# Hybrid decoder layer: waits of the output projection by chunk, second-norm reads shared by two engines, another order around the last transposes, last tile in halves

**Profiler page.** The page is one execution under the profiler, slowest core; times in us unless marked ns, Lnnn a source line. Parts: engine busy times, 40 slices in busy tenths (PEclk is TensorE's granted clock), DMA queues, the critical chain, the costliest instruction groups (busy, mean ns, idle before and its releaser), DMA issues.

```text
span 1098.1 us, 21686 instructions; the slowest of 8 cores (1087.8 to 1098.1 us)
## 1 busy us (share of the span) xinstructions
PE 1014.7 (92%) x7648; PEld 546.4 (50%) x7648; DVE 622.2 (57%) x952; ACT 577.1 (53%) x778; POOL 243.4 (22%) x288
## 2 busy tenths in 40 slices
PE   0489999989899999999899979999999999999998
PEld 0445555434567666666544534444444444444443
DVE  1457434677453323323143549995698649875985
ACT  3367343444799999999636544440244204421430
POOL 1124456523000000340000013431133202320330
PEclk9899999999899999999689989999999999999999
DMA  8955437302011110477500013421043203320315
GB/s 239 289 149 151 78 70 125 67 12 39 1 22 22 21 16 17 108 168 161 154 2 1 1 43 93 96 39 20 21 115 58 39 1 77 78 39 1 77 72 235
DMA packets 34936, 82.74 MB, mean 75 GB/s; under 512 B 19472, under 2 KB 19472, under 8 KB 32400
## 3 DMA queue, kind: packets, MB, share of 16 engines
q1 hardware_dynamic: 29504, 55.13, 16.8%
q0 software_dynamic: 5328, 26.23, 14.7%
HBM read 94.99 MB, written 8.39 MB: 94 GB/s over the span
## 4 chain that ended last, share of the span: by engine, by line
PE 78%; DVE 9%; issue 5%; DMA 4%; ACT 3%; SPq 0%; DVEq 0%; ACTq 0%
PE psum L582 66%; PE psum L751 7%; DVE arena L1184 4%; DMA arena<-w_ada 4%; DVE arena L938 3%; PE psum L605 2%; PE psum L626 1%; PE psum L790 1%; ACT arena L914 1%; ACT arena L838 1%; DVE arena L1143 1%; ACT arena L865 1%; DVE arena L1015 0%; PE psum L693 0%; ACT arena L897 0%
## 5 line engine op out<-in xcount | busy, mean ns | idle before, releaser
L582 PE MATMUL psum<-arena 128*128 128x512 bf16 (+9 forms) x4640 | 904.3, 345 | 63.4 <-DVE arena L987 41.4
L582 PEld LDWEIGHTS psum<-arena 128*128 128x128 bf16 (+3 forms) x4640 | 391.7, 99 | 468.1 <-issue 95.5
L897 ACT ACTIVATE arena<-psum 128x1024 bf16<-128x1024 f32 x272 | 252.8, 1082 | 11.2 <-PE psum L582 10.2
L1184 DVE SCALAR_TENSOR_TENSOR arena<-psum,arena 128x1023 f32<-128x1023 f32 (+1 forms) x176 | 224.5, 1280 | 44.5 <-ACT arena L930 34.1
L938 DVE TENSOR_TENSOR arena<-psum,arena 128x1024 f32<-128x1024 f32 (+7 forms) x253 | 174.0, 703 | 128.1 <-PE psum L582 111.3
L576 POOL TENSOR_TENSOR arena<-arena 128x1024 bf16<-128x1024 f32 x44 | 107.9, 2452 | 466.7 <-ACT arena L900 256.2
L930 ACT ACTIVATE arena<-psum,arena 128x1024 f32<-128x1024 f32 x88 | 105.7, 1201 | 78.5 <-PE psum L582 60.7
L751 PEld LDWEIGHTS psum<-arena 128*128 128x128 bf16 x2176 | 100.0, 100 | 52.7 <-issue 19.2
L751 PE MATMUL psum<-arena 128*128 128x65 bf16 x2176 | 113.9, 196 | 7.4 <-DVE arena L938 6.1
L929 ACT ACTIVATE arena<-psum 128x2 f32<-128x2 f32 x44 | 7.5, 171 | 190.6 <-PE psum L582 185.4
L1143 DVE RECIPROCAL arena<-psum 128x4 f32<-128x4 f32 x64 | 11.7, 182 | 150.7 <-PE psum L751 150.6
(11 more groups left out here) (88 smaller groups left out, 388.5 us busy)
## 6 DMA issues: line engine op xcount, KB each, us to landing
arena<-x SPq DMA_DIRECT2D x32, 512.0 KB, 15.0
arena<-w_up POOLq DMA_DIRECT2D x22, 512.0 KB, 5.2
arena<-w_down SPq DMA_DIRECT2D x22, 512.0 KB, 3.7
arena<-w_ada SPq DMA_DIRECT2D x4, 2048.0 KB, 31.4
arena<-w_ada POOLq DMA_DIRECT2D x8, 1024.0 KB, 9.9
out<-arena SPq DMA_DIRECT2D x16, 512.0 KB, 2.7
arena<-w_in POOLq DMA_DIRECT2D x6, 1024.0 KB, 11.1
arena<-w_out SPq DMA_DIRECT2D x8, 512.0 KB, 4.1
```

The lines of the kernel that those rows point to most:

```text
L582: return e.matmul(out, lhsT=lhsT, rhs=rhs, start=start, stop=stop)
L897: e.activation(out=pt[n % NPT], in_=psum[:, ((n + 2) % 3) * 1024:((n + 2) % 3) * 1024 + 1024], func=AF.Exp).then_inc(p_sb, 1)
L1184: return e.scalar_tensor_tensor(out=cbuf[:, c_lo:c_hi], in0=src, scalar=cw[:, q_, ch:ch + 1], in1=cbuf[:, c_lo:c_hi], op0=ALU.mult, op1=AL ...
```

**Timings so far.**

| | us |
|---|---|
| time, median of 3 runs | 1099.3 (1099.28 to 1102.51) |
| profiled execution, its own time | 1099.7 |
| its span in the profile, slowest core | 1098.1 (cores: 1087.8 to 1098.1) |
| TensorE busy | 1014.7 (92%) |
| VectorE busy | 622.2 (57%) |
| ScalarE busy | 577.1 (53%) |
| GpSimd busy | 243.4 (22%) |
| share of TensorE in the chain that ended last | 78% |
| share of VectorE in it | 9% |

**Computes.**

```python
...
    o = jnp.concatenate([to_bhtd(o_moba).reshape(b, t, MOBA_WIDTH),
                         to_bhtd(o_fox).reshape(b, t, FOX_WIDTH)], axis=-1)
    x = x + gt1 * (o @ w_out)

    hn = rms_norm(x, g_ffn) * (1.0 + sc2) + sh2
    u = hn @ w_up
    u_pad = jnp.pad(u, ((0, 0), (CONV_WIDTH - 1, 0), (0, 0)))
    u = sum(conv_w[i] * u_pad[:, i:i + t] for i in range(CONV_WIDTH)) + conv_b
    a, val = jnp.split(u, 2, axis=-1)
    x = x + gt2 * ((jax.nn.silu(a) * val) @ w_down)
...
```

**Modification.** Four parts. TensorE waits for the transposed attention output by chunk, ahead of every fourth projection tile, and not for all of it before the first; it waits for the last read of attention's output bank ahead of tile 3, whose buffer holds that bank. Of each pair of column blocks in a `tr` entry ScalarE reads the first and VectorE the second, with a semaphore each. The last four `tr` entries are spread among the entries of FFN units 0 and 1, and a unit waits only for the half of the rows that it reads. The last tile of the last down projection is computed, added and stored in two halves of 512 columns.

```diff
-    RING += [("up", pos[(0, 0)], 0), ("up", pos[(0, 0)], 1)] + [("tr", 3, kp) for kp in range(4)]
+
+    assert UNITS[0] == (0, 0) and UNITS[1] == (1, 0)
+    RING += [("up", 0, 0), ("up", 0, 1), ("tr", 3, 0), ("tr", 3, 1), ("up", 1, 0), ("tr", 3, 2), ("up", 1, 1), ("tr", 3, 3)]
...
-            done_units = UNITS[1:12]
+            done_units = UNITS[2:12]
...
-        for i in range(NT):
+        for i in range(NT - 1):
             e.wait_ge(y_sb, 48 + i + 1)
             e.dma_start(out=out_t[i], in_=x1[:, i, :]).then_inc(out_done, 16)
-        e.wait_ge(out_done, 16 * NT)
+        for cb in range(2):
+
+            e.wait_ge(y_sb, 64 + cb)
+            e.dma_start(out=out_t[NT - 1][:, cb * 512:(cb + 1) * 512], in_=x1[:, NT - 1, cb * 512:(cb + 1) * 512]
+                        ).then_inc(out_done, 16)
+        e.wait_ge(out_done, 16 * (NT + 1))
...
         e.wait_ge(wout_sb, 8)
-        for c in range(4):
-            for q_ in range(2):
-                e.wait_ge(oT_in[q_][c], 64)
         for u in RING:
...
             if u[0] == "yo":
                 i = u[1]
+                if i % 4 == 0:
+
+                    for q_ in range(2):
+                        e.wait_ge(oT_in[q_][i // 4], 64)
+                if i == 3:
+
+                    e.wait_ge(o_sb, 64)
...
-                e.wait_ge(hnT_sb, 16 if uc == 0 else 32)
+                e.wait_ge(h2A_sb, 8 * half + 8)
+                e.wait_ge(h2D_sb, 8 * half + 8)
...
-                for ml, m in enumerate(GM[g]):
-                    if i % 8 == 0:
+                halves = (g, i) == (len(GSZ) - 1, NT - 1)
+                for (ml, cb) in ([(ml, cb) for cb in range(2) for ml in range(gs)] if halves else
+                                 [(ml, cb) for ml in range(gs) for cb in range(2)]):
+                    m = GM[g][ml]
+                    if i % 8 == 0 and cb == 0:
                         e.wait_ge(hT_sb, pos[(m, i // 8)] + 1)
...
+                    if halves and ml == gs - 1 and cb == 0:
+                        last.then_inc(yd_ps, 1)
                 last.then_inc(yd_ps, 1)
...
                 e.wait_ge(tr_ps, 32 + 4 * g + kp + 1)
-                for k in (2 * kp, 2 * kp + 1):
-                    e.activation(out=hn2T[:, k, g * 512:(g + 1) * 512], in_=ring_buf(u)[:, (k % 2) * 512:(k % 2) * 512 + 512],
-                                 func=AF.Identity, bias=ab2[:, 8 + k:9 + k], scale=ab2[:, k:k + 1]).then_inc(hnT_sb, 1)
+                e.activation(out=hn2T[:, k, g * 512:(g + 1) * 512], in_=ring_buf(u)[:, 0:512], func=AF.Identity,
+                             bias=ab2[:, 8 + k:9 + k], scale=ab2[:, k:k + 1]).then_inc(h2A_sb, 1)
...
+            elif u[0] == "tr":
+                g, kp = u[1], u[2]
+                k = 2 * kp + 1
...
+                e.wait_ge(tr_ps, 32 + 4 * g + kp + 1)
+                e.tensor_scalar(out=hn2T[:, k, g * 512:(g + 1) * 512], in0=buf[:, 512:1024], scalar1=ab2[:, k:k + 1],
+                                scalar2=ab2[:, 8 + k:9 + k], op0=ALU.mult, op1=ALU.add).then_inc(h2D_sb, 1)
...
-                tt(x1[:, i, :], buf, x1[:, i, :], ALU.add).then_inc(y_sb, 1)
+                if (g, i) == (len(GSZ) - 1, NT - 1):
+                    for cb in range(2):
+                        half = slice(cb * 512, (cb + 1) * 512)
+                        e.wait_ge(yd_ps, 64 + cb)
+                        tt(x1[:, i, half], buf[:, half], x1[:, i, half], ALU.add).then_inc(y_sb, 1)
+                else:
+                    tt(x1[:, i, :], buf, x1[:, i, :], ALU.add).then_inc(y_sb, 1)
```

More of the change, by code:

```diff
@@ L360, in build_program @@
     ss_sb, sd_sb, rstd_sb, xn_sb = S("ss_sb"), S("sd_sb"), S("rstd_sb"), S("xn_sb")
-    tr_ps, hA_sb, hD_sb, hnT_sb = S("tr_ps"), S("hA_sb"), S("hD_sb"), S("hnT_sb")
+    tr_ps, hA_sb, hD_sb = S("tr_ps"), S("hA_sb"), S("hD_sb")
     pads, pj_ps, tab_sb = S("pads"), S("pj_ps"), S("tab_sb")
@@ L375, in build_program @@
     wout_sb = S("wout_sb")
-    yo_ps, x1_sb = S("yo_ps"), S("x1_sb")
+    yo_ps, x1_sb, h2A_sb, h2D_sb = S("yo_ps"), S("x1_sb"), S("h2A_sb"), S("h2D_sb")
     u_ps, c2_sb, tap_sb, c0_sb = S("u_ps"), S("c2_sb"), S("tap_sb"), S("c0_sb")
@@ L763, in ring_free @@
                 elif v[0] == "tr":
-                    e.wait_ge(hnT_sb, 8 * v[1] + 2 * v[2] + 2)
+                    e.wait_ge(h2A_sb, 4 * v[1] + v[2] + 1)
+                    e.wait_ge(h2D_sb, 4 * v[1] + v[2] + 1)
                 elif v[0] == "up":
@@ L809, in pe_program @@
                     e.wait_ge(wdn_sb, GM[g][-1] + 1)
-                for ml, m in enumerate(GM[g]):
-                    if i % 8 == 0:
+                halves = (g, i) == (len(GSZ) - 1, NT - 1)
[3 more added lines that the diff above has]
+                    if i % 8 == 0 and cb == 0:
                         e.wait_ge(hT_sb, pos[(m, i // 8)] + 1)
-                    for cb in range(2):
-                        last = mm(buf[:, cb * 512:(cb + 1) * 512], hT[:, m % NHT, i * 128:(i + 1) * 128],
-                                  wdnb[:, ml, cb * 512:(cb + 1) * 512], ml == 0, ml == gs - 1)
+                    last = mm(buf[:, cb * 512:(cb + 1) * 512], hT[:, m % NHT, i * 128:(i + 1) * 128],
+                              wdnb[:, ml, cb * 512:(cb + 1) * 512], ml == 0, ml == gs - 1)
+                    if halves and ml == gs - 1 and cb == 0:
+                        last.then_inc(yd_ps, 1)
                 last.then_inc(yd_ps, 1)
@@ L909, in act_program @@
                 g, kp = u[1], u[2]
+                k = 2 * kp
                 if g == 0 and kp == 0:
                     e.wait_ge(ab_sb, 9)
+                    for c in range(4):
+                        for q_ in range(2):
+                            e.wait_ge(oT_in[q_][c], 64)
                 e.wait_ge(tr_ps, 32 + 4 * g + kp + 1)
-                for k in (2 * kp, 2 * kp + 1):
-                    e.activation(out=hn2T[:, k, g * 512:(g + 1) * 512], in_=ring_buf(u)[:, (k % 2) * 512:(k % 2) * 512 + 512],
-                                 func=AF.Identity, bias=ab2[:, 8 + k:9 + k], scale=ab2[:, k:k + 1]).then_inc(hnT_sb, 1)
+                e.activation(out=hn2T[:, k, g * 512:(g + 1) * 512], in_=ring_buf(u)[:, 0:512], func=AF.Identity,
+                             bias=ab2[:, 8 + k:9 + k], scale=ab2[:, k:k + 1]).then_inc(h2A_sb, 1)
             elif u[0] == "up":
@@ L1176, in dve_program @@
                     norm_scale(i)
+            elif u[0] == "tr":
+                g, kp = u[1], u[2]
+                k = 2 * kp + 1
+                if g == 0 and kp == 0:
+                    e.wait_ge(ab_sb, 9)
+                    for c in range(4):
+                        for q_ in range(2):
+                            e.wait_ge(oT_in[q_][c], 64)
+                e.wait_ge(tr_ps, 32 + 4 * g + kp + 1)
+                e.tensor_scalar(out=hn2T[:, k, g * 512:(g + 1) * 512], in0=buf[:, 512:1024], scalar1=ab2[:, k:k + 1],
+                                scalar2=ab2[:, 8 + k:9 + k], op0=ALU.mult, op1=ALU.add).then_inc(h2D_sb, 1)
             elif u[0] == "up":
```

**Estimate beforehand.** The prediction took TensorE to set the time around the change, with a VectorE-bound stretch later. Its terms, 3.5 + 2.0 + 2.2 + 0.7 = 8.4 us less, gave 1090.9 us, range 1087.5 to 1094.5.

**Effect.** Faster: a run takes 0.95% less time than it did.

The changed kernel takes 1089.74 us (median of 5 runs, 1087.9 to 1090.33). Its ratio to the kernel before is 0.9905, 95% interval 0.9888 to 0.9921: about 10.4 us of 1099.3, where the prediction had 8.4. Of the five runs of the kernel before that it was set beside, four took 1099.28 to 1102.51 us; the fifth, 1126.64, fell into a slower state of the chip and is left out of the ratio.

A forecast was written before the change was run, and what follows sets the result against it.

The forecast's parts named there:

- the clock was already low at the end of attention, so I count nothing for it: At the projection's start: the clock was low before TensorE's idle stretch, so removing the wait gains nothing through the clock.
- The forecast of 3.5 us for this term: Ahead of the output projection: waiting by chunk removes nearly all of TensorE's 3.57 us wait for the last transposing DMA.
- The returns from transposes: Three returns from transposes to projection: VectorE takes the second piece, TensorE restarts one read earlier, 0.65 us each, 2.0 us.
- The last transposes: Around FFN units 0 to 2: unit 1 fills TensorE's gap, about 4 us idle comes later; 2.2 us gained.
- The way to slower: Ahead of the VectorE-bound stretch: 16 new reads, about 10 us, join the path, reordering gains nothing; 1105 us; slower 0.02.
- The stretch bound by VectorE: Behind unit 3's first part, VectorE busy 78.45 of 82 us: moves along by the 2.2 us taken there.
- The last tile: At the kernel's end: the last add halves from 1.23 to 0.6 us and the store is smaller; 0.7 us gained.

**Why the time came out at 1089.7 us.**

**The main cause** is that TensorE no longer waits for the whole transposed attention output ahead of the output projection, and that with this idle stretch the low clock behind it went too. Of the 10.4 us between the two profiles' slowest cores, 6.4 lie between attention's last matmul and the first transpose of the second norm: 27.07 us before, 20.64 after. With the wait by chunk as the only change the stretch was 20.64 to 20.66 us on all eight cores, so that one wait carries the largest part of the gain. It was worth more than its own 3.6 us, because TensorE's idleness also brought the low clock: with the wait kept and 16 matmuls put in it whose result nobody reads, the clock stayed at 1.00 and the mean stretch fell from 26.68 to 24.64 us. The Trainium skill (TensorE: Matmul & The Clock Gate, "What's actually happening") describes a gate that lets through half the clock's pulses when the engine has been idle and all when it has been busy; around these idle stretches the traces agree: the granted clock read 0.50 from 549 to 555 us, behind the idle stretch ahead of the projection, and 1.00 on all eight cores where that stretch was filled. Late in attention they do not: on the slowest core of the kernel before the clock read 0.50 from 530 to 540 us while TensorE was busy 9.62 of the 10.

**The step that failed: "the clock was already low at the end of attention, so I count nothing for it".** This is a mean over the end of attention on the slowest core, 0.52 from 530 to 546 us, and not the clock at the moment that counts. Even on that core it was back at 1.00 from 546 to 548 us and fell again inside the idle stretch, to 0.50 from 549 us; on core 5 of the same profile it was 1.00 until attention ended. The first 96 matmuls took 22.1 to 23.5 us on the eight cores (23.5 on the slowest), 20.5 to 20.7 after the change: 2.8 us on the slowest core that the prediction put at nothing. The forecast of 3.5 us for this term was 2.9 us short, which is more than the whole miss of the sum.

**The returns from transposes: 2.0 us forecast, 1.2 measured.** The forecast was 0.65 us at each of three returns, because VectorE takes every second read. The mechanism was right (TensorE restarts after one read and not two), the size was not. The second and third return gained 0.56 us each (1.02 to 0.46; the 1.26 us of idle time that the forecast started from belong to the first return alone). The first gained 0.12 us on every core, because the change also put eight waits for chunks ahead of ScalarE's first read. With these waits added and ScalarE still the only reader, the first return got 0.44 us longer on every core; with them moved to an earlier, idle moment in the changed kernel, TensorE's idle time there fell by 0.68 us on every core, from 1.14 to 0.46. The Trainium skill (Perfetto Trace Analysis, "Identifying Dependency Chains") says that an instruction waiting on several engines may have separate semaphore instructions inserted ahead of it; here the eight waits are written in the kernel, and ScalarE's 0.57 us of idle time ahead of its first read agrees with such instructions being worked off one by one, though no row shows them singly.

**The last transposes: 2.2 us forecast, 2.4 measured, and right by luck.** The forecast let the new order fill TensorE's gap, and foresaw that VectorE's taps would stand ahead of its last read and hold TensorE for about 4 us (4.13 measured, on every core, and the clock fell behind it on all eight). With VectorE's read put ahead of those taps the idle time fell to 2.36 us, so that part of the mechanism is shown. But the prediction overlooked the condition by which an FFN unit waits only for its own half of the rows. Put alone into the kernel before, it shortens the stretch from the last transposes to TensorE's end from 464.0 to 457.6 us on every core. With the old order and everything else as changed the stretch is 457.2 us; the changed kernel has 461.3 on average. So the half-wait gives 6.4 us, the shared reads some 0.4 more here, and the new order gives 4.2 back: it exchanges a gap that the half-wait had already removed for a new one of 4.13 us and a new fall of the clock. Two errors, in opposite directions, made a term that looked right. The half-wait alone is worth as much as the wait by chunk, and the kernel is faster in spite of the new order.

**The last tile: 0.7 us forecast, 0.56 measured.** The last add fell from 1.23 to 0.69 us. From its end to the end of the program it was 3.44 us before and 3.48 after on the slowest cores; on all eight 3.42 to 3.57 before and 3.46 to 4.41 after. The smaller store gave nothing, and on most cores took a little.

**The way to slower** (all 16 new reads of VectorE on the path, 1105 us) did not come: they are 12.8 us of VectorE (0.80 each), but the only one that visibly held TensorE was the last, through the taps ahead of it. The stretch bound by VectorE moved along with its start, as forecast: counted from the first of the last transposes, its taps start about 2.4 us earlier from unit 3 on to the end.

**The sum.** 6.4 + 1.2 + 2.4 + 0.56 less 0.2 for attention is 10.4 us, against 8.4; the measured 1089.74 us lies within the range.

**What stays open.** Why some cores run long stretches ahead of the change at a lower granted clock, which decides when the slowest core ends attention. In the kernel before, two cores of eight read 0.61 and 0.64 from 525 to 536 us, the other six 1.00; these two ended attention last. In the profile with the moved waits attention ended at 563.5 us on core 0 and at 537.7 on core 3. Some 20 of these 26 us were lost before attention began (302.8 us against 282.6), where core 0 read 0.78 from 100 to 200 us and core 3 0.95; the rest followed late in attention. Nothing that the change touches comes before that. Open too is what the new order would do without the half-wait, as no run has it.

**What to carry to other kernels.**

Price an idle stretch of the bounding engine with the clock that follows it, and look at all cores, in short stretches up to the very moment, before saying what the clock was before: here 3.6 us of waiting cost 6. Before reordering work to fill a gap, ask of every condition behind the gap whether it is wider than the data that is read; narrowing one condition gave 6.4 us, and the reordering on top of it took 4.2 away. Where work is interleaved on one in-order engine, the piece that the bounding engine waits for goes ahead of the pieces it does not, and a list of waits goes where its engine is idle.

**What the runs showed of the hardware.**

- The same idle stretch does not always bring the low clock. Behind 2.36 us of idle TensorE it fell on three cores of eight, and cost those 1.65 us; behind 1.77 us, with matmuls directly after the transposes that followed, it fell on none of the eight in two kernels; behind the 3.6 to 4.1 us ahead of the projection (4.5 in rows that lack their first record) the first 96 matmuls were slow (22.1 to 23.5 us and not 20.7) on all 16 cores of the two kernels that kept that wait unfilled.
- VectorE's multiply and add from PSUM, 128x512 float32 to bfloat16, took 0.80 us, and not the 0.6 that half of the 1.23 us add suggested; the next one starts 0.72 us after it. The Trainium skill (VectorE: DVE Perf Modes, "The TRN2 errata") gives 120 cycles and one for each element, divided by the speed-up of the mode, at 0.96 GHz for an operation from PSUM to SBUF. With 512 elements and no speed-up that is an estimate of 0.66 us; the measurement decides.
- Stores of half the size behind the last add did not end earlier: 3.46 to 4.41 us on the eight cores against 3.42 to 3.57.
- Eight waits that are already satisfied, put ahead of ScalarE's first read, held up TensorE by 0.44 us where they were added and by 0.68 us where they were taken away.
